# The first one-hot by one two-step operation per token, and the second one-hot split six and two

## The diff under test

The first one-hot is made token by token: eight tensor_scalar of 128x128 (compare with i1, multiply by the gate, both columns read per partition from PSUM), with a copy of the iota in PSUM made once ahead of the rounds. The second one-hot of six tokens comes from VectorE in one compare of 128x768, that of two tokens from GpSimd and ScalarE (128x256 each). O2a, now read in both halves of TensorE's round, waits for the second half of the round before. TensorE waits for O2b only at its seventh token. The compare-to-multiply semaphore goes, buffers in SBUF move.

```diff
--- before.py
+++ after.py
@@ -66,6 +66,7 @@
 
 
 GATE_SCALE = 2.0 ** 15
+WIDE = 6
 
 
 def qg_chunk(m):
@@ -161,9 +162,9 @@
                           for name, t in (("firstH", tmp[0]), ("firstL", tmp[1])))
 
         O1 = nc.alloc_sbuf_tensor_at("O1", [P, 8, NK], F32, offset=base_hot)
-        O2a = nc.alloc_sbuf_tensor_at("O2a", [P, 4, NK], F16, offset=base_hot + 8 * NK * 4)
-        gate_w = nc.alloc_sbuf_tensor_at("gate_w", [P, T], F32, offset=base_hot + 10 * NK * 4)
-        O2b = nc.alloc_sbuf_tensor_at("O2b", [P, 2, 4, NK], F16, offset=base_hot + 12 * NK * 4)
+        O2a = nc.alloc_sbuf_tensor_at("O2a", [P, WIDE, NK], F16, offset=base_hot + 8 * NK * 4)
+        gate_w = nc.alloc_sbuf_tensor_at("gate_w", [P, T], F32, offset=base_hot + 11 * NK * 4)
+        O2b = nc.alloc_sbuf_tensor_at("O2b", [P, 2, 8 - WIDE, NK], F16, offset=base_hot + 13 * NK * 4)
         gate_h = gate_w[:, :].bitcast(F16).rearrange("p (t x) -> p t x", x=2)
         assert base_hot + 20 * NK * 4 <= base
 
@@ -266,6 +267,7 @@
 
 
         gate_l, i1_l, i2_l = ps[:, 2, 0:T], ps[:, 2, T:2 * T], ps[:, 3, 0:T]
+        iota_p = ps[:, 3, T:T + NK]
         v_second = ps[:, 4, 0:T].rearrange("p (r k) -> p r k", k=TOPK)
         i_second = ps[:, 4, T:2 * T].rearrange("p (r k) -> p r k", k=TOPK)
         place_key = ps[:, 5, 0:T].rearrange("p (r k) -> p r k", k=TOPK)
@@ -318,7 +320,7 @@
         lists_ready, lt_mm, lt_ready, exp_in, exp_ready = (
             sem("lists_ready"), sem("lt_mm"), sem("lt_ready"), sem("exp_in"), sem("exp_ready"))
         hot2_ready = [sem(f"hot2_ready{i}") for i in range(2)]
-        gm_ready, prod_ready, eq_ready = sem("gm_ready"), sem("prod_ready"), sem("eq_ready")
+        gm_ready, prod_ready = sem("gm_ready"), sem("prod_ready")
         dist_ready, dist2_ready = sem("dist_ready"), sem("dist2_ready")
         hot_ready, gate_mm, gate_out = sem("hot_ready"), sem("gate_mm"), sem("gate_out")
 
@@ -440,11 +442,12 @@
                 for j in range(4):
                     step(j, g)
 
-        iota4 = iota.unsqueeze(1).broadcast_to([P, 4, NK])
-
-        def of_four(row, e, half):
-
-            return row[:, 8 * e + 4 * half:8 * e + 4 * half + 4].unsqueeze(2).broadcast_to([P, 4, NK])
+        def iotas(n):
+            return iota.unsqueeze(1).broadcast_to([P, n, NK])
+
+        def of_tokens(row, e, k, n):
+
+            return row[:, 8 * e + k:8 * e + k + n].unsqueeze(2).broadcast_to([P, n, NK])
 
         def bout_bank(n):
 
@@ -1622,6 +1625,8 @@
             dve.wait_ge(gate_low, 1)
             dve.tensor_copy(gate_l, gate_w[:, :]).then_inc(gate_packed, 1)
             dve.wait_ge(lt_ready, 1)
+            dve.tensor_copy(iota_p, iota).then_inc(gate_packed, 1)
+            dve.wait_ge(gate_packed, 2)
 
             def gated_round(e):
 
@@ -1643,25 +1648,21 @@
 
                 if e >= 1:
                     dve.wait_ge(gate_mm, 2 * e - 1 + half)
-                dve.tensor_tensor(O1[:, 4 * half:4 * half + 4, :], iota4, of_four(i1_l, e, half),
-                                  ALU.is_equal).then_inc(eq_ready, 1)
-
-            def hot_gated(e, half):
-
-                o = O1[:, 4 * half:4 * half + 4, :]
-                dve.wait_ge(eq_ready, 2 * e + half + 1)
-                if e == 0:
-                    dve.wait_ge(gate_packed, 1)
-                dve.tensor_tensor(o, o, of_four(gate_l, e, half), ALU.mult).then_inc(hot_ready, 1)
+                for n in range(4 * half, 4 * half + 4):
+                    t = 8 * e + n
+                    hot = dve.tensor_scalar(O1[:, n, :], iota_p, i1_l[:, t:t + 1], gate_l[:, t:t + 1],
+                                            ALU.is_equal, ALU.mult)
+                hot.then_inc(hot_ready, 1)
 
             for e in range(ROUNDS):
                 hot_first(e, 0)
-                dve.tensor_tensor(O2a[:, :, :], iota4, of_four(i2_l, e, 0), ALU.is_equal).then_inc(hot2_ready[0], 1)
-                hot_gated(e, 0)
+                if e >= 1:
+                    dve.wait_ge(gate_mm, 2 * e)
+                dve.tensor_tensor(O2a[:, :, :], iotas(WIDE), of_tokens(i2_l, e, 0, WIDE), ALU.is_equal)\
+                    .then_inc(hot2_ready[0], 1)
                 hot_first(e, 1)
                 if e >= 2:
                     product_round(e - 2)
-                hot_gated(e, 1)
                 if e >= 1:
                     gated_round(e - 1)
                 if e == 24:
@@ -1927,7 +1928,8 @@
             def distance(e):
                 if e >= 2:
                     pool.wait_ge(gate_mm, 2 * e - 2)
-                pool.tensor_tensor(O2b[:, e % 2, :, :], iota4, of_four(tmp[2], e, 1), ALU.subtract).then_inc(dist_ready, 1)
+                pool.tensor_tensor(O2b[:, e % 2, :, :], iotas(8 - WIDE), of_tokens(tmp[2], e, WIDE, 8 - WIDE),
+                                   ALU.subtract).then_inc(dist_ready, 1)
 
             distance(0)
             pool_low(C_U + TOP + 2)
@@ -2490,11 +2492,13 @@
                 for n in range(8):
                     half, k = n // 4, n % 4
                     if k == 0:
-                        pe.wait_ge(hot2_ready[half], e + 1)
+                        pe.wait_ge(hot2_ready[0], e + 1)
                         pe.wait_ge(hot_ready, 2 * e + half + 1)
+                    if n == WIDE:
+                        pe.wait_ge(hot2_ready[1], e + 1)
                     for part in (1, 0):
                         mm = pe.matmul(ps[:, gate_bank(e) + half, k * P:(k + 1) * P], O1[:, n, :].bitcast(F16).rearrange("p (i x) -> p i x", x=2)[:, :, part],
-                                       (O2a, O2b[:, e % 2])[half][:, k, :], start=(part == 1), stop=(part == 0))
+                                       O2a[:, n, :] if n < WIDE else O2b[:, e % 2, n - WIDE, :], start=(part == 1), stop=(part == 0))
                     if k == 3:
                         mm.then_inc(gate_mm, 1)
                 pe.wait_ge(gelu_ready, TOP + e - 1)
```

## What the kernel has to compute

```
top_v, top_i = lax.top_k(sc, 16)          # per head and key half
best_v, best_j = lax.top_k(cand_v, 16)    # of the pairs
ids   = take_along_axis(cand_id, best_j)  # expert = i1 * 128 + i2
gates = softmax(best_v)
a = einsum('td,ted->te', x, u_tab[ids]);  w = gates * gelu(a)
y = einsum('te,ted->td', w, v_tab[ids])
```

## Baseline

| | |
|---|---|
| median of 3 runs | 1291.79 us (1289.13 to 1293.04) |
| span of the profiled execution | 1288.8 us (its own time is not given; the fastest of the runs is 0.3 us above the span, the slowest 4.2) |
| busy, share of the span | TensorE 97%, weight loads 88%, VectorE 76%, ScalarE 59%, GpSimd 30% |
| granted TensorE clock | 0.997 of full |
| stage of the 32 rounds | 584 to 721 us |
| largest groups of VectorE in the stage | L1655 x64, 43.9 us; L1646 x64, 43.8 us; L1659 x32, 21.9 us |
| GpSimd's and ScalarE's part of the second one-hot | L1930 x32, 33.4 us; L911 x32, 23.1 us; L909 x32, 20.1 us |

### One profiled run, no edit

How to read it: one execution, slowest core, us unless ns; L and a number is a source line. 1 busy time by engine, 2 the same in 40 slices (tenths; PEclk the granted TensorE clock), 3 DMA queues, 4 the chain that set the end, 5 groups by cost and what they waited for, 6 DMA issues and landing times.

```text
span 1288.8 us, 26239 instructions
## 1 busy us (share of the span) xinstructions
PE 1253.4 (97%) x8596; PEld 1136.5 (88%) x8596; DVE 980.7 (76%) x1851; ACT 756.8 (59%) x1293; POOL 385.8 (30%) x254
## 2 busy tenths in 40 slices
PE   7999999999999989999999999999999999999997
PEld 7999999898999979999999888888888888888885
DVE  6999988997987767997999765656666666666666
ACT  6434454565766655558999645455555555555554
POOL 1189812225160147788888200000000000000000
PEclk9999999999999999999999999999999999999999
DMA  9978876453776245554443565556665556655662
GB/s 374 336 243 258 263 252 224 162 169 111 246 236 210 92 157 177 168 182 146 129 139 122 163 192 184 193 182 227 210 192 184 184 189 195 183 185 185 195 187 74
DMA packets 69344, 248.15 MB, mean 193 GB/s; under 512 B 7968, under 2 KB 8352, under 8 KB 68512
## 3 DMA queue, kind: packets, MB, share of 16 engines
q1 hardware_dynamic: 59920, 213.04, 51.1%
q10 hardware_dynamic: 9360, 34.27, 7.9%
HBM read 244.66 MB, written 2.62 MB: 192 GB/s over the span
## 4 chain that ended last, share of the span: by engine, by line
PE 60%; DVE 8%; ACT 6%; issue 3%; POOL 2%; DMA 0%; DVEq 0%; POOLq 0%; ACTq 0%
PE ps L2525 27%; PE ps L1952 11%; PE ps L2536 10%; PE ps L2538 5%; DVE O L1655 2%; ACT WH L506 2%; DVE O L1646 2%; PE ps L2123 1%; DVE A L1632 1%; ACT A L917 1%; DVE WL L1035 1%; ACT O2b L911 1%; POOL tmp L1891 1%; PE ps L2142 1%; ACT O2b L909 1%
## 5 line engine op out<-in xcount | busy, mean ns | idle before, releaser
L1035 DVE TENSOR_TENSOR WL<-raw,WH 128x1024 fp32r<-128x1024 f32 x320 | 407.1, 1278 | 84.4 <-ACT WH L506 81.1
L506 ACT ACTIVATE WH<-raw 128x1024 fp32r<-128x1024 f32 x392 | 409.8, 1052 | 51.8 <-PE ps L2538 19.6
L1952 PE MATMUL ps<-X,WH 128*128 128x256 f32 x1888 | 349.6, 286 | 2.0 <-DVE WL L1035 1.8
L1952 PEld LDWEIGHTS ps<-X,WH 128*128 128x128 f32 x1888 | 293.4, 192 | 3.1 <-DVE WL L1035 2.4
L1952 PE MATMUL ps<-X,WL 128*128 128x256 f32 x944 | 266.9, 283 | 0.0
L2536 PE MATMUL ps<-X,WH 128*128 128x512 f32 x576 | 205.6, 397 | 0.0
L2525 PE MATMUL ps<-WH,wvL 128*128 128x512 f32 x496 | 195.5, 394 | 0.0
L2525 PE MATMUL ps<-WL,wvH 128*128 128x512 f32 x496 | 195.3, 394 | 0.0
L2525 PE MATMUL ps<-WH,wvH 128*128 128x512 f32 x496 | 195.3, 394 | 0.0
L1918 POOL TENSOR_TENSOR WL<-raw,WH 128x1024 fp32r<-128x1024 f32 x72 | 173.5, 2412 | 59.0 <-ACT WH L506 58.9
L1952 PEld LDWEIGHTS ps<-X,WL 128*128 128x128 f32 x944 | 180.5, 191 | 0.0
(11 more groups left out here) (358 smaller groups left out, 2280.3 us busy)
## 6 DMA issues: line engine op xcount, KB each, us to landing
raw<-stream SPq DMA_DIRECT2D x392, 512.0 KB, 4.2
ada<-adaT ACTq DMA_DIRECT2D x47, 512.0 KB, 4.3
bias<-att_bias ACTq DMA_DIRECT2D x8, 512.0 KB, 4.9
x<-xT ACTq DMA_DIRECT2D x2, 512.0 KB, 5.7
raw<-stream SPq DMA_DIRECT2D x4, 256.0 KB, 5.9
ws<-wsT SPq DMA_DIRECT2D x1, 1024.0 KB, 8.4
lng<-rows SPq DMA_DIRECT2D x1, 1024.0 KB, 7.6
lnb<-rows SPq DMA_DIRECT2D x1, 1024.0 KB, 8.6
```

The costliest lines, as they stand in the source:

```text
L506: act.activation(WH[:, slot, :], raw[:, slot, :], ACT.Copy).then_inc(h_done, 1)
L1035: dve.tensor_tensor(WL[:, slot, :], raw[:, slot, :], WH[:, slot, :].bitcast(F32), ALU.subtract).then_inc(l_done, 1)
L1952: mm = pe.matmul(out_ap, a(kc), b(kc), start=(first and kc == 0 and i == 0), stop=(last and kc == KC - 1 and i == 2))
```

## Timing with the edit

New time over old: 1.0082, so slower.

The changed kernel takes 1301.13 us (median of 6 runs, 1299.40 to 1302.72) against 1291.30 for the kernel before: 1.0082 times the time, 95% interval 1.0070 to 1.0093, so it is slower by about 10 us (1302.6 was predicted). The profiled execution took 1300.79 us with a span of 1298.4; before, the span was 1288.8.

A forecast was written before the change was run, and what follows sets the result against it. The prediction took ScalarE to set the stage's rounds at first and VectorE later, with VectorE bounding them after the change. + 16.5 less 4.4 of slack less 1.3 at the start gave + 10.8 on 1291.79: 1302.6 us, 8-in-10 range 1294 to 1311.

The forecast's parts named there:

- VectorE sets every round: In the 32-round stage, VectorE's added work lengthens the rounds, except for the first 4.4 us of slack.
- Part 1: First one-hot: eight two-pointer operations per round cost VectorE 2.68 us, against 2.40 removed.
- p: Start-to-start time of the new first one-hot operations on VectorE: 0.335 us taken, bounds 0.20 and 0.43, break-even 0.29.
- upper neighbour: Spacing of a 128-column operation with two PSUM pointers, put at 0.345 us; the lower, with SBUF pointers, at 0.32.
- Part 2: Second one-hot, six and two: VectorE's compare grows from 512 to 768 columns, 0.27 us more per round.
- The wait of O2a: VectorE's wait for TensorE's previous half round: covered by 1.0 us of other work, so costs nothing; uncovered up to 0.8 a round.
- The sum of the 30 rounds: Rounds 2 to 31: + 0.55 us each on VectorE, + 16.5, less 4.4 of early slack, gives + 12.1 us.
- The start: Before round 2's gated operation: shorter GpSimd and ScalarE passes save 1.3 us, bounds 0 and - 1.8.
- The sum, + 10.8: Whole stage: + 12.1 for the rounds and - 1.3 at the start, added to the median 1291.79.
- The rival with free pointers: First one-hot spacing 0.20 us, TensorE bound at 3.90 per round: 6.9 us faster, 1284.9; faster side chance 0.14.
- The rival with one pointer hidden: First one-hot spacing 0.26 us, only the second pointer's cost hidden: 1286.5; within the faster side's chance 0.14.
- The bound of 0.43 without any overlap: First one-hot operations reading only PSUM do not overlap, 0.43 us apart: + 33.6 us, 1325; chance 0.04.

The follow-up runs named there:

- e1: Changed kernel with the first one-hot put back to four 128x512 operations, so the six-and-two split alone: 1292.53 us, 1.0014 times the time before.
- e4: Changed kernel with the index as pointer scalar from PSUM and a constant for the gate: 1285.54 us, 0.9952 times the time before.
- e3: Changed kernel with constants in place of both pointer scalars, index and gate: 1282.59 us, 0.9938 times the time before.
- e6: Changed kernel with the one operation firstL moved behind the first half of O1 of round 25: 1298.27 us, 1.0058 times the time before.
- e7: Changed kernel with both pointer scalars read from SBUF, the iota still from PSUM: 1298.44 us, 1.0057 times the time before.
- e5: Changed kernel with the first one-hot's iota read from SBUF, pointers still in PSUM: 1354.87 us, 1.0505 times the time before.

## Afterwards

### Why the prediction was right, and where its terms were off

- *VectorE sets every round*: right. It has no idle time from 591.45 to 726.22, and e1 to e4 move with its time until TensorE is next. The rounds take 4.07 us early (599.53 to 603.60) and 4.85 late, where 4.15 and 4.8 were foretold.
- *Part 1, p = 0.335 between the new operations*: 0.33 measured, so 2.64 us and not 2.68 for eight. The prediction's upper neighbour was added up wrongly (0.29 + 0.13 - 0.08 is 0.34, not 0.345); the middle of its two neighbours is the 0.33 that was measured. e3 and e4 show what it is made of: 0.20 for 128 columns and the plain fixed part, 0.065 for each pointer. The rates read from single-column operations at the end of the kernel and from 256-column ones elsewhere carried over to a row of four.
- *Part 2, 0.27 more for the wider compare*: 0.26. The wait of O2a: none, as worked out (e1).
- *The sum of the 30 rounds, + 12.1*: measured + 12.28, but partly for another reason. With the measured 0.33 and 0.86, the round grows by 0.50, so 15.0 - 4.4 = 10.6. The missing 1.7 is put down to firstL, whose follower starts 2.30 us after it in place of 0.34: 1.96 more, 0.3 over what is missing. So that + 12.1 met + 12.28 is luck: the terms that were on the list are 1.5 too large (0.005 in p, 0.01 in the compare, times 30), and a loss of some 2 us was not on it. The omitted term is a collision: the change moved GpSimd's passes and VectorE's order against each other, and the one operation of the stage with two SBUF inputs fell into a pass. Before, it had started 0.27 us ahead of one, and I did not ask what it would meet after.
- *The start, - 1.3*: - 1.26 from the copy of the gates on, - 1.58 from the first O1 operation, which the copy of the iota now delays by 0.3. That this copy would be hidden was right. L920 of round 0 (L917 before) started at 589.78, 6.8 us after VectorE's first O1 operation, where before it was 8.4. GpSimd's half took 0.60 us, not the 0.5 assumed, and ScalarE's two had spacings of 0.46 and 0.41. The two on GpSimd and the two on ScalarE are 1.3 us shorter in all.
- *The sum, + 10.8 on 1291.79*: the stage grew by 11.0. The base was the median of three runs; six gave 1291.30. The timed difference is 9.8, and the change of the spans 9.6, of which - 1.5 lies ahead of the stage (above) and + 0.1 behind it; whether the timed runs hold as much of that scatter is not known.
- *The rival with free pointers, 1284.9*: e3 is that case and measured 1282.59. TensorE's round is 3.80 when it waits for nothing, not 3.90; the one I took the earlier trace rows is 0.10 longer, and what made it so was not looked into. The rival with one pointer hidden (1286.5) answers to e4, 1285.54.
- *The bound of 0.43 without any overlap* was not met.
- TensorE's clock is no term of the prediction. Behind its gap of 2.0 us at firstL it was at the lower level part of the time (0.83 and 0.75 of full in two windows of 4 us):

```profile
696.00:700.00 4.00, 2.98 (x27) 2.87 (x28) 4.00 (x12) 1.93 (x3) 2.90 (x2) 0.83 0.26 76
700.00:704.00 4.00, 4.00 (x36) 3.96 (x35) 4.00 (x10) 1.32 (x4) 0.00 (x0) 0.75 0.26 103
```

VectorE stayed full in these windows, so within the stage it cost nothing that the trace shows. In e6, where TensorE's gap there is 0.7 us, the same windows have 1.00. The median of e6 is 2.9 us below the changed kernel's, but the two profiled spans differ by 1.8 only: 1.3 in the stage, 0.4 ahead of it and 0.1 behind it. So nothing of the clock is seen behind the stage either; the rest of the 2.9 is within the 3 us by which the runs scatter.

### What to carry to other kernels

Price a small VectorE operation by the start-to-start distance, and count its pointer scalars: fusing two passes over 512 columns into four operations with two pointers each saves 0.53 us of columns and adds 0.65 us of fixed parts (two times 0.60 against four times 0.33). Work moved between engines is worth the most where the limit differs, so split it round by round: the same split that loses 1.4 us everywhere gains 4 when each round gets its own. And ask of each operation with two SBUF inputs, or at the double rate, where GpSimd's passes will lie after the change. The answer can hang on a few tenths of a microsecond.

### What the runs showed of the hardware that was not expected

- A pointer scalar costs VectorE 0.065 us of start-to-start distance, and a second one as much again (0.20, 0.265 and 0.33 us for 128 columns from PSUM; e3, e4 and the changed kernel); with both in SBUF it is 0.32 (e7).
- With the data in SBUF the same eight operations per round, 0.265 us apart when alone, made the kernel 54 us slower than with the data in PSUM, since they stand still through GpSimd's passes of 2.4 us (e5). An operation with one input in PSUM is not held up (O2a at 620.33 in e5), nor is one with its data in PSUM and its pointers in SBUF (e7).
- The waiting goes both ways: GpSimd's pass of 2.41 us took 2.66, 2.69 and 3.12 us when firstL ran beside it at full pace (e1, e4, e7).
- GpSimd's subtraction over 256 columns takes 0.60 us where 512 took 1.05, so 0.15 of it is fixed (an estimate from the two). ScalarE's square and relu over 256 columns last 0.42 and 0.51 where 512 took 0.63 and 0.72.
